# Where the modulation weights are weighed: out of the first attention, into the products around it

## The chip, the cores and the metric
The kernel runs on one core of one Trainium2 chip. The metric is the device time of one execution in microseconds (us). TensorE (PE) multiplies, VectorE (DVE) and ScalarE (ACT) work elementwise, GpSimd (POOL) and SyncE (SP) mostly issue transfers. Each engine takes its instructions strictly in the order in which its program has them, and waits on semaphores that others raise.

## The reference, cut to what matters
Two blocks follow one another over 256 tokens of 1024 channels. The first has two layers. Each layer draws six vectors from a conditioning vector, and these scale, shift and gate its two halves:

```
silu_c = silu(c)
mod_l  = split(silu_c @ w_mod[i] + b_mod[i], 6)      # w_mod[i]: 1024 x 6144
u_l    = modulate(rms_norm(h_lat, norm_mix_pre[i]), mod_l[0], mod_l[1])
y_l    = differential_attention(u_l, u_c, ...)        # layer 0; a Hyena mixer in layer 1
h_lat  = h_lat + mod_l[2] * rms_norm(y_l, norm_mix_post[i])
v      = modulate(rms_norm(h_lat, norm_mlp_pre[i]), mod_l[3], mod_l[4])
h_lat  = h_lat + mod_l[5] * rms_norm(squared_relu_mlp(v, ...), norm_mlp_post[i])
```

All is float32. The second block (a mixer with four branches, a mixture of 16 experts) isn't touched by the change.

## The kernel before, in words
All large weights come as one stream of chunks of 1 MB (128 x 2048 float32), in an order that `weight_stream` writes out. Chunk i goes through slot i mod 3 of a ring (`RING = 3`):

- SP loads `raw` (L483) when the slot's previous chunk has been worked off by DVE (`lo_ready`).
- A chunk of a product is split into a high and a low part so that three fast matmuls give float32 accuracy. ACT writes `whi` (L1091, `split` of the scalar block) once PE has used the slot's previous chunk (`chunk_used`), and DVE writes `wlo` (L1514). PE waits for it in `weights_ready` and multiplies in `tiles` or `by_token` (L526 to L528, L581 to L583).
- A chunk of modulation weights (`w_mod`) isn't multiplied by PE. DVE weighs it (`weigh`, L1526): eight dependent instructions sum the eight row groups, each times its entry of silu(c), into `macc`. PE then sums over partitions with a vector of ones (`modulation`, L592) into one fixed place of PSUM, and DVE drains that into `modv` (L1538). Before a modulation PE waits for the drain of the one before it (`mod_drained`).

Every engine walks the stream in the same order. At chunk i ACT and DVE split or weigh chunk i + 3; DVE does so first and then drains chunk i, if it is a modulation chunk:

```
for i, g, q in items(I_QKV, I_ATT):
    split(i + RING)
    if g is None:
        modulation(i, q)
        continue
    if 1 <= g <= 8:
        rope(g - 1)
```

In the key products (g = 0 to 3, latent and context tokens, twice the matmuls) and the query products (g = 4 to 7) DVE also rotates the result of the product before (`rope`, L1635 to L1638). The value products are g = 8 to 11. ACT first copies a product out of PSUM (L1154, L1156, L1159), then splits.

Of 96 pairs of modulation columns, 16 tiles are made at the start, and 40 chunks of two tiles each come in the stream: one behind each of the 12 query, key and value products, 8 in a row for the attention (`ATT_MODS`), one behind every second product of both halves of the first MLP (8 + 8), and 4 in the second half of the second MLP.

The attention goes through 16 units u (8 heads, 2 halves of the queries). PE computes scores (L695), DVE the maximum (L1670, L1671), ACT the exponentials (L1170), DVE normalises and subtracts (`combine`, L1679 to L1683), PE transposes (L703), ACT copies (L1188), PE multiplies by the values (L711, every second unit). At every even u DVE additionally splits or weighs one chunk and drains one modulation. Behind it come the output product (`out_rows("post0", I_AO)`), the first MLP, the Hyena mixer with its output product (`out_rows("post1", I_HO)`) and the second MLP.

Of the kernel before, what the change touches and what calls it, by code (L numbers as in the profile page):

```python
# [51 lines left out]
U0, V0, GATE0, REC0, Q0, KV0, NSAG0, XD0, MG0 = 0, 512, 1024, 1536, 2048, 2560, 3328, 3352, 3864  # L52


ATT_MODS = 8
START_TILES = 16


def weight_stream():

    def cols(a, n):
        return tuple(range(a, a + n))

    def mat(name, lead, c0):
        return (name, lead, 0, D, cols(c0, 256))

    def down(name, lead, c0):
        return (name, lead, 0, MIX, cols(c0, 512))

    def mlp(layer):  # L70
        return [mat("w_mlp_in", (layer,), 256 * j) for j in range(16)] + \
            [("w_mlp_out", (layer,), D * g, D, cols(256 * m, 256)) for m in range(4) for g in range(4)]

    out = [mat("attn_w_qkv", (0,), c0 + 256 * j) for c0 in (D, 0, 2 * D) for j in range(4)]
    out += [mat("attn_w_out", (0,), 256 * j) for j in range(4)]
    out += mlp(0)
    out += [mat("hy_w_in", (0,), c0 + 256 * j) for c0 in (2 * D, D, 0) for j in range(4)]
    out += [mat("hy_w_out", (0,), 256 * j) for j in range(4)]
    out += mlp(1)
    kv = lambda n: cols(KV0 + 128 * n, 128)  # L80
    qcol = lambda j: cols(Q0 + 64 * j, 64) + cols(Q0 + 256 + 64 * j, 64)
    for c in [kv(0) + kv(1), kv(2) + kv(4), qcol(0) + qcol(1), qcol(2) + qcol(3), kv(3) + kv(5), cols(NSAG0, 24)]:
        out.append(("w_in_2", (0,), 0, D, c))
    for c0 in (REC0, REC0 + 256, GATE0, GATE0 + 256, XD0, XD0 + 256, V0, V0 + 256, U0, U0 + 256):
        out.append(mat("w_in_2", (0,), c0))
    for n in BRANCH_ORDER:
        out += [mat("w_in_2", (0,), MG0 + D * n + 256 * j) for j in range(4)]
        out += [down("w_branch_2", (0, n), 512 * j) for j in range(2)]
    out += [mat("w_out_2", (0,), 256 * j) for j in range(4)]
    gate = lambda e: [mat("moe_w_gate_2", (0, e), 256 * j) for j in range(2)]  # L90
    upx = lambda e: [mat("moe_w_up_2", (0, e), 256 * j) for j in range(2)]
    dnx = lambda e: [down("moe_w_down_2", (0, e), 512 * j) for j in range(2)]
    out += gate(0) + upx(0)
    for e in range(1, EXPERTS):
        out += gate(e) + dnx(e - 1) + upx(e)
    out += dnx(EXPERTS - 1)


    after = {w: 1 for w in range(12)}
    after[11] += ATT_MODS  # L100
    after.update({16 + w: 1 for w in range(1, 16, 2)})
    after.update({32 + w: 1 for w in range(1, 16, 2)})
    after.update({80 + w: 1 for w in range(2, 16, 4)})
    stream, at, mods = [], [], []
    for w, entry in enumerate(out):
        at.append(len(stream))
        stream.append(entry)
        for _ in range(after.get(w, 0)):
            layer, tile = divmod(2 * len(mods) + START_TILES, 48)
            mods.append(len(stream))  # L110
            stream.append(mat("w_mod", (layer,), P * tile))
    assert 2 * len(mods) + START_TILES == 96
    return stream, at, mods
# [4 lines left out]

I_QKV, I_AO, I_MLP0, I_HY, I_HO, I_MLP1, I_PROJ, I_BR, I_WO, I_MOE = (AT[w] for w in (0, 12, 16, 48, 60, 64, 96, 112, 136, 140))
I_OUT0, I_OUT1 = AT[32], AT[80]  # L120
I_ATT = I_AO - ATT_MODS


def items(first, last):

    g = 0
    for i in range(first, last):
        if i in MODS:
            yield i, None, MODS.index(i)
        else:  # L130
            yield i, g, None
            g += 1


def weights_up_to(i):
# [89 lines left out]
def program(nc, A, out):  # L225
# [78 lines left out]
    with stack:  # L304
# [216 lines left out]
        def _(pe):  # L521
# [19 lines left out]
            def weights_ready(i, n=None, step=0):  # L541
                pe.wait_ge(s("lo_ready"), up(i + 1, n, step))
# [121 lines left out]
                src = kbuf[:, 2 * r:2 * r + 2, T:2 * T] if r < 4 else qbuf[:, 2 * (r - 4):2 * (r - 4) + 2, :]  # L664
                mm(ps[:, 4 + r % 2, :], rot, src, start=True, stop=True).then_inc(s("roped"), 1)

            for i, g, q in items(I_QKV, I_ATT):
                if g is None:
                    modulation(i, q)
                    continue  # L670
                b = 2 * (g % 2)
                if g >= 2:
                    pe.wait_ge(s("qkv_drained"), g - 1)
                weights_ready(i)
                if g < 4:

                    ins = tiles(i, lambda m, x_i: ps[:, b + m, (1 - x_i) * T:(2 - x_i) * T], [lat, con_x],
                                x_wait=("x", "ctx") if g == 0 else None)
                elif g < 8:
                    ins = tiles(i, lambda m, _: ps[:, b, m * T:(m + 1) * T], [lat])  # L680
                else:
                    ins = by_token(i, lambda tt: ps[:, b + tt // 2, (tt % 2) * 256:(tt % 2) * 256 + 256], [con_x, lat])
                used(ins)
                if 1 <= g <= 8:
                    rope(g - 1)
                if 7 <= g <= 9:
                    filter_layer(g - 7)
# [46 lines left out]
            for u in range(2 * HEADS + 4):  # L734
                if u < 2 * HEADS:
                    scores(u)
                if 2 <= u <= 2 * HEADS + 1:
                    turn_weights(u - 2)
                if u == 2 * HEADS + 1:
                    for hd in range(6):  # L740
                        sum_head_squares(hd)
                if u >= 5 and u % 2:
                    values((u - 5) // 2)
                if u % 2 == 0 and u < 2 * HEADS:
                    modulation(I_ATT + u // 2, MODS.index(I_ATT + u // 2))
            sum_head_squares(6)
            sum_head_squares(7).then_inc(s("o_sumsq"), 1)
            idle_work(3, 8)
# [6 lines left out]

            def out_rows(tag, i0, xs=(uhi, ulo), x_wait=None):

                for g in range(4):
                    weights_ready(i0 + g)
                    used(tiles(i0 + g, lambda m, _: ps[:, g, m * T:(m + 1) * T], [xs], x_wait=x_wait if g == 0 else None))  # L760
                sum_squares(tag, 4)

            idle_work(3, 6)
# [317 lines left out]
        def _(act):  # L1081
# [62 lines left out]
            for dst, src in [(zfeat[0:33, :], A["zfeat"]), (fw1[0:33, :], A["hy_filt_w1"]), (fw2[0:HD], A["hy_filt_w2"]),  # L1144
                             (fpar[0:HD, :], A["fpar"])]:
                act.dma_start(dst, src).then_inc(s("filter_loaded"), 16)
            for i, g, q in items(I_QKV, I_ATT):
                if g is None:
                    split(i + RING)
                    continue  # L1150
                b = 2 * (g % 2)
                product(i)
                if g < 4:
                    ins = fn(kbuf[:, 2 * g:2 * g + 2, :], ps[:, b:b + 2, :], ACT.Copy)  # L1154
                elif g < 8:
                    ins = fn(qbuf[:, 2 * (g - 4):2 * (g - 4) + 2, :], ps[:, b, :].rearrange("p (m t) -> p m t", m=2), ACT.Copy)  # L1156
                else:
                    v0 = (g - 8) * 256
                    ins = fn(vbuf[:, :, v0:v0 + 256], ps[:, b:b + 2, :].rearrange("p b (t c) -> p (b t) c", t=2), ACT.Copy)  # L1159
                ins.then_inc(s("qkv_drained"), 1)  # L1160
                split(i + RING)
                if 7 <= g <= 9:
                    filter_sin(g - 7)
# [16 lines left out]
            for u in range(2 * HEADS + 4):  # L1180
                if u < 2 * HEADS:
                    exps(u)
                if 2 <= u <= 2 * HEADS + 1:
                    v = u - 2
                    act.wait_ge(s("att_turned"), v + 1)
                    if v >= 4:
                        act.wait_ge(s("o_ready"), v // 2 - 1)
                    fn(atb[:, (v // 2) % 2, :, (v % 2) * P:(v % 2 + 1) * P], ps[:, 4 + v % 2, :].rearrange("p (k q) -> p k q", k=4),  # L1188
                       ACT.Copy).then_inc(s("att_copied"), 1)
                if u % 2 == 0 and u < 2 * HEADS:  # L1190
                    split(I_ATT + u // 2 + RING)
                if u >= 5 and u % 2:
                    hd = (u - 5) // 2
                    act.wait_ge(s("o_ready"), hd + 1)
# [6 lines left out]

            def take_rows(tag, i0, bias=None):

                for g in range(4):
                    product(i0 + g)
                    dst = slice(2 * g, 2 * g + 2)
                    if bias is None:
                        src = ps[:, g, :].rearrange("p (m t) -> p m t", m=2)
# [2 lines left out]
                    else:  # L1211
# [2 lines left out]
                            fn(y[:, 2 * g + m, :], ps[:, g, m * T:(m + 1) * T], ACT.Identity, bias=b)  # L1214
                            ins = fn(sq[:, 2 * g + m, :], ps[:, g, m * T:(m + 1) * T], ACT.Square, bias=b)
                        ins.then_inc(s("squares"), 1)
                    split(i0 + g + RING)

            take_rows("post0", I_AO)
            root("post0", 4)  # L1220
# [280 lines left out]
        def _(dve):  # L1501
# [152 lines left out]
                chain(stt(a, r, -c2, a, ALU.mult, ALU.add))  # L1654
                ts(a, a, top, -top, ALU.min, ALU.max).then_inc(s("filter_arg"), 1)

            for i, g, q in items(I_QKV, I_ATT):
                split(i + RING)
                if g is None:
                    modulation(i, q)  # L1660
# [3 lines that stand above are left out]
                if 7 <= g <= 9:  # L1664
                    filter_argument(g - 7)
# [24 lines left out]
            for u in range(2 * HEADS + 1):  # L1690
                if u < 2 * HEADS:
                    max_of(u)
                if u:
                    combine(u - 1)
                if u % 2 == 0 and u < 2 * HEADS:
                    split(I_ATT + u // 2 + RING)
                    modulation(I_ATT + u // 2, MODS.index(I_ATT + u // 2))
            modulated(I_AO)
            gate_of(2, pcol("mix_post", 0, 8), 0, 2)
            scale_of(3, pcol("mlp_pre", 0, 8), 0, 4)  # L1700
# [16 lines left out]
                if c:  # L1717
                    low_heads(c - 1)
            low_heads(3)
            for g in range(4):  # L1720
                split(I_AO + g + RING)
            postnorm("post0", 2)

            def low_squared(tag, g, c, n=None, step=0):
# [82 lines left out]
                if g in (6, 7):  # L1807
                    taps_of(1, g - 6)
            gate_of(6, pcol("mix_post", 8, 8), 1, 2)
            scale_of(3, pcol("mlp_pre", 8, 8), 1, 4)  # L1810
            dve.wait_ge(s("spec_stored"), 4)
            for half in range(2):
                a = slice(half * 512, half * 512 + 512)
# [17 lines left out]
                a = slice(4 * half, 4 * half + 4)  # L1831
                tt(hv[:, a, :], hv[:, a, :], hx0[:, a, :], ALU.mult).then_inc(s("normed"), 1)
            low("hy", hv, uhi, ulo)
            for g in range(4):
                split(I_HO + g + RING)
            postnorm("post1", 6)
            mlp(1, "mlp1", I_MLP1)

# [396 lines left out]
```

## Time and profile before

| what | value |
|---|---|
| time, median of 3 runs | 1939.43 us (1939.19 to 1945.26) |
| the profiled execution | 1944.3 us, span 1942.5 us |
| PE busy | 1816.0 us, 93% of the span |
| DVE busy | 1174.5 us, 60% |
| ACT busy | 750.6 us, 39% |
| mean granted TensorE clock | 0.961 |

Slices of the page's second part are 48.6 us long. PE is at 9 tenths or more in nearly all of them; the first, and slices 5 and 6 with the attention, stand at 6. Start-to-start distances matter more than durations: matmuls overlap, and successive vector instructions overlap by some 0.08 us.

### The profile page before, as it was taken

The page shows a single profiled execution, that of the slowest core. Times are in us where ns is not written, and L with a number is a line of the kernel's source. Part 1 is how long each engine was busy: PE and PEld are TensorE (multiplying, and loading weights), DVE is VectorE, ACT ScalarE, POOL GpSimd, SP SyncE. Part 2 cuts the span into 40 slices and gives each one's busy share as a digit, 9 for nine tenths or more (in the row PEclk, how much of TensorE's full clock was granted, in tenths as well). Part 3 has the DMA queues.
Part 4 walks back from the last instruction along what each step waited for, and adds up shares of the span by engine and source line. Part 5 has one row for each costly group of instructions (what it writes and reads, how often), then busy time and mean ns, then how long its engine had stood idle before and what let it go on. Part 6 is the DMA issues. An engine that isn't in the chain of part 4 may idle for free.

```text
span 1942.5 us, 32746 instructions
## 1 busy us (share of the span) xinstructions
PE 1816.0 (93%) x13650; PEld 1705.9 (88%) x13650; DVE 1174.5 (60%) x1550; ACT 750.6 (39%) x851; POOL 10.9 (1%) x24
## 2 busy tenths in 40 slices
PE   6899669999998999999999999989999999999996
PEld 6889447899987768999989988889899999999996
DVE  6677883677767575455544667645365555555654
ACT  1222353454333324653323554423334334343332
POOL 0000000000000000000100000000000000000000
PEclk8899788999999999999989999998899999999998
DMA  8255421366763212455634432332255455554541
GB/s 315 93 197 194 152 94 58 113 247 243 265 248 130 87 66 87 155 191 210 245 127 152 174 131 93 116 140 89 98 184 184 183 183 184 181 186 177 190 174 63
DMA packets 43580, 310.74 MB, mean 160 GB/s; under 512 B 5239, under 2 KB 5624, under 8 KB 6952
## 3 DMA queue, kind: packets, MB, share of 16 engines
q1 hardware_dynamic: 41904, 302.80, 42.9%
q0 software_dynamic: 1200, 5.58, 0.9%
q8 instruction: 66, 1.08, 0.2%
q10 hardware_dynamic: 392, 1.12, 0.2%
q14 instruction: 18, 0.15, 0.0%
HBM read 308.44 MB, written 1.05 MB: 159 GB/s over the span
## 4 chain that ended last, share of the span: by engine, by line
PE 80%; DVE 13%; ACT 3%; issue 2%; DMA 1%; ACTq 0%; SPq 0%; DVEq 0%
PE ps L526 22%; PE ps L528 22%; PE ps L527 22%; DVE macc L1526 3%; DVE wlo L1514 2%; PE ps L599 2%; ACT whi L1091 2%; PE ps L645 1%; PE ps L581 1%; PE ps L583 1%; PE ps L582 1%; PE ps L632 1%; DVE y L1569 1%; DVE small L1670 1%; PE ps L893 1%
## 5 line engine op out<-in xcount | busy, mean ns | idle before, releaser
L1514 DVE TENSOR_TENSOR wlo<-raw,whi 128x2048 fp32r<-128x2048 f32 x237 | 542.4, 2291 | 403.2 <-ACT whi L1091 401.9
L526 PE MATMUL ps<-uhi,whi 128*128 128x256 f32 x2496 | 716.4, 287 | 16.7 <-DVE ulo L1556 6.0
L527 PE MATMUL ps<-uhi,wlo 128*128 128x256 f32 x2496 | 709.0, 284 | 0.0
L528 PE MATMUL ps<-ulo,whi 128*128 128x256 f32 x2496 | 708.6, 284 | 0.0
L1091 ACT ACTIVATE whi<-raw 128x2048 fp32r<-128x2048 f32 x237 | 452.3, 1911 | 382.4 <-PE ps L528 362.2
L526 PEld LDWEIGHTS ps<-uhi,whi 128*128 128x128 f32 x2496 | 481.7, 193 | 27.3 <-issue 19.4
L527 PEld LDWEIGHTS ps<-uhi,wlo 128*128 128x128 f32 x2496 | 482.0, 193 | 0.9 <-issue 0.7
L528 PEld LDWEIGHTS ps<-ulo,whi 128*128 128x128 f32 x2496 | 481.6, 193 | 0.0
L526 PE MATMUL ps<-ehi,whi 128*128 128x256 f32 x512 | 144.7, 283 | 5.7 <-DVE elo L2136 5.7
L526 PE MATMUL ps<-hid_hi,whi 128*128 128x256 f32 x512 | 144.9, 283 | 1.6 <-ACTq L1252 1.6
L527 PE MATMUL ps<-ehi,wlo 128*128 128x256 f32 x512 | 144.4, 282 | 0.0
L528 PE MATMUL ps<-elo,whi 128*128 128x256 f32 x512 | 144.3, 282 | 0.0
L528 PE MATMUL ps<-hid_lo,whi 128*128 128x256 f32 x512 | 143.9, 281 | 0.0
L527 PE MATMUL ps<-hid_hi,wlo 128*128 128x256 f32 x512 | 143.8, 281 | 0.0
L1526 DVE SCALAR_TENSOR_TENSOR macc<-raw,csil,macc 128x256 f32<-128x256 f32 x280 | 135.8, 485 | 10.0
L526 PEld LDWEIGHTS ps<-ehi,whi 128*128 128x128 f32 x512 | 97.1, 190 | 5.9 <-DVE elo L2136 5.9
L526 PEld LDWEIGHTS ps<-hid_hi,whi 128*128 128x128 f32 x512 | 96.5, 189 | 2.4 <-ACTq L1252 2.4
L527 PEld LDWEIGHTS ps<-ehi,wlo 128*128 128x128 f32 x512 | 97.2, 190 | 0.0
L528 PEld LDWEIGHTS ps<-elo,whi 128*128 128x128 f32 x512 | 97.1, 190 | 0.0
L527 PEld LDWEIGHTS ps<-hid_hi,wlo 128*128 128x128 f32 x512 | 96.5, 189 | 0.0
L528 PEld LDWEIGHTS ps<-hid_lo,whi 128*128 128x128 f32 x512 | 96.4, 188 | 0.0
L539 PE MATMUL ps<-con 128*128 128x256 f32 x346 | 80.3, 389 | 1.2 <-ACTq L1228 1.2
(354 smaller groups left out, 2057.2 us busy)
## 6 DMA issues: line engine op xcount, KB each, us to landing
raw<-weights_in SPq DMA_DIRECT2D x277, 1024.0 KB, 4.8
mstart<-mod_start_in SPq DMA_DIRECT2D x4, 2048.0 KB, 19.8
w1c<-cmp_w_in POOLq DMA_DIRECT2D x1, 2048.0 KB, 15.3
h<-x_in SPq DMA_DIRECT2D x1, 1024.0 KB, 7.9
ctx<-ctx_in SPq DMA_DIRECT2D x1, 1024.0 KB, 18.6
y<-decay_in ACTq DMA_DIRECT2D x1, 1024.0 KB, 4.7
out<-y SPq DMA_DIRECT2D x4, 256.0 KB, 2.5
conb<-const_b_in POOLq DMA_DIRECT2D x1, 656.0 KB, 7.0
```

The lines of the kernel that those rows point to most:

```text
L526: mm(o, w0, x0, start=first, stop=False, **kw)
L527: mm(o, w1, x0, start=False, stop=False, **kw)
L528: return mm(o, w0, x1, start=False, stop=last, **kw)
L539: mm(ps[:, bank, 0:T], ones, ccol("cos"), start=True, stop=True)
L581: mm(o, a0, w0, start=k == 0, stop=False)
L582: mm(o, a0, w1, start=False, stop=False)
L583: ins = mm(o, a1, w0, start=False, stop=k == KT - 1)
L599: ins = mm(ps[:, bank, 0:T], ones, src[:, k, :], start=k == 0, stop=k == KT - 1)
L632: ins = mm(ps[:, b + k, :], dft[:, t0, (2 * kind + k) * P:(2 * kind + k + 1) * P], (tapf if kind else taps)[:, t0, :], start=t0 == 0, stop ...
L1091: fn(whi[:, sl, :], raw[:, sl, :], ACT.Copy).then_inc(s("hi_ready"), 1)
L1514: tt(wlo[:, sl, :], raw[:, sl, :], f32(whi[:, sl, :]), ALU.subtract).then_inc(s("lo_ready"), 1)
L1526: ins = ts(acc, w, c, None, ALU.mult) if k == 0 else stt(acc, w, c, acc, ALU.mult, ALU.add)
```

## The change
The eight chunks no longer lie in the attention. The order of the stream becomes: two modulation chunks behind each of the four key products, one behind query products 0 and 2 (none behind 1 and 3), one behind each value product; the first half of the first MLP keeps its eight; its second half has 11 in place of 8 (behind w = 1, 2, 3, 5, 6, 7, 9, 10, 11, 13, 14 of 0 to 15); and three lie behind the first three of the Hyena mixer's four output products. The count stays 40. The attention's loops lose the split, the weighing and the modulation. The scale for the second MLP is computed behind the Hyena output products, since its last vectors are now made there.

```diff
-    after = {w: 1 for w in range(12)}
-    after[11] += ATT_MODS
+    after = {0: 2, 1: 2, 2: 2, 3: 2, 4: 1, 6: 1, 8: 1, 9: 1, 10: 1, 11: 1}
     after.update({16 + w: 1 for w in range(1, 16, 2)})
-    after.update({32 + w: 1 for w in range(1, 16, 2)})
+    after.update({32 + w: 1 for w in range(1, 15) if w % 4})
+    after.update({60 + w: 1 for w in range(3)})
...
+def out_items(i0):
+
+    return items(i0, AT[AT.index(i0) + 3] + 1)
...
-            for i, g, q in items(I_QKV, I_ATT):        # PE, ACT and DVE
+            for i, g, q in items(I_QKV, I_AO):
...
-                if u % 2 == 0 and u < 2 * HEADS:       # PE, in the attention
-                    modulation(I_ATT + u // 2, MODS.index(I_ATT + u // 2))
...
-                if u % 2 == 0 and u < 2 * HEADS:       # ACT, in the attention
-                    split(I_ATT + u // 2 + RING)
...
-                if u % 2 == 0 and u < 2 * HEADS:       # DVE, in the attention
-                    split(I_ATT + u // 2 + RING)
-                    modulation(I_ATT + u // 2, MODS.index(I_ATT + u // 2))
...
-            scale_of(3, pcol("mlp_pre", 8, 8), 1, 4)
             dve.wait_ge(s("spec_stored"), 4)
...
-            for g in range(4):
-                split(I_HO + g + RING)
+            for i, g, q in out_items(I_HO):
+                split(i + RING)
+                if g is None:
+                    modulation(i, q)
+            modulated(I_MLP1)
+            scale_of(3, pcol("mlp_pre", 8, 8), 1, 4)
             postnorm("post1", 6)
```

PE's and ACT's loops over the output products go over `out_items` in the same way.

## Rows read from the trace of the kernel before

**Rows 1.** The page, part 4: the chain that ended last, by engine.
```profile
PE 80%; DVE 13%; ACT 3%; issue 2%; DMA 1%; ACTq 0%; SPq 0%; DVEq 0%
```
**Rows 2.** Busy time by stretch: us, PE, PEld, DVE, ACT, POOL, granted clock, DMA.
```profile
82.30:121.00 38.70, 38.70 (x314) 37.26 (x313) 22.95 (x39) 9.72 (x7) 0.00 (x0) 1.00 0.51 195
121.00:153.00 32.00, 29.78 (x219) 26.08 (x219) 30.90 (x52) 11.34 (x9) 0.00 (x0) 1.00 0.64 230
153.00:202.10 49.10, 49.10 (x403) 47.44 (x404) 35.17 (x70) 9.82 (x9) 0.00 (x0) 1.00 0.53 189
...
210.80:293.60 82.80, 53.89 (x199) 31.84 (x199) 73.80 (x148) 39.16 (x94) 0.00 (x0) 0.79 0.32 114
293.60:317.50 23.90, 22.94 (x81) 15.07 (x81) 7.35 (x12) 6.27 (x12) 0.00 (x0) 0.79 0.00 1
...
461.50:560.10 98.60, 97.27 (x815) 96.57 (x814) 67.35 (x90) 35.73 (x26) 0.00 (x0) 1.00 0.71 261
725.50:748.90 23.40, 23.38 (x194) 23.37 (x195) 7.96 (x4) 10.18 (x16) 0.00 (x0) 1.00 0.25 90
```
**Rows 3.** Timeline, ACT behind the first key product: start us, us, what.
```profile
82.46 1.02 ACT L1154 ACTIVATE kbuf<-ps 128x1024 f32<-128x1024 f32 x1 [8.47 <-PE ps L528]
83.38 1.90 ACT L1091 ACTIVATE whi<-raw 128x2048 fp32r<-128x2048 f32 x1
```
**Rows 4.** Timeline, DVE behind the second key product.
```profile
94.40 0.35 DVE L1526 TENSOR_SCALAR macc<-raw,csil 128x256 f32<-128x256 f32 x1 [5.59 <-PE ps L528]
...
98.31 0.68 DVE L1635 TENSOR_TENSOR sq<-ps,con 128x512 f32<-128x512 f32 x1
...
100.24 2.29 DVE L1514 TENSOR_TENSOR wlo<-raw,whi 128x2048 fp32r<-128x2048 f32 x1
102.44 0.15 DVE L1538 TENSOR_TENSOR modv<-ps,par 128x2 f32<-128x2 f32 x1
```
**Rows 5.** Timeline, PE between the second and the third key product.
```profile
94.12 1.02 PE L665 MATMUL ps<-kbuf,con 128*128 128x512 f32 x2
94.98 0.50 PE L592 MATMUL ps<-con,macc 128*128 128x1 f32 x4
```
**Rows 6.** PE alone by stretch, behind 4.77 us of idling: us, PE, clock.
```profile
72.07:75.75 3.68, 3.68 (x18) 0.56 0.08 21
```
**Rows 7.** Timeline, DVE in the attention.
```profile
222.35 0.35 DVE L1526 TENSOR_SCALAR macc<-raw,csil 128x256 f32<-128x256 f32 x1
...
226.32 1.21 DVE L1670 TENSOR_REDUCE small<-ps 128x2 f32<-128x1024 f32 x1
...
229.43 1.22 DVE L1670 TENSOR_REDUCE small<-ps 128x2 f32<-128x1024 f32 x1
...
232.53 0.35 DVE L1526 TENSOR_SCALAR macc<-raw,csil 128x256 f32<-128x256 f32 x1
```
**Rows 8.** Timeline, PE in the attention, at half and at full clock.
```profile
251.63 2.08 PE L695 MATMUL ps<-kbuf,qbuf 64*128 64x512 f32 x4
253.64 1.12 PE L703 MATMUL ps<-con,ebuf 128*128 128x128 f32 x4
...
263.24 0.66 PE L703 MATMUL ps<-con,ebuf 128*128 128x128 f32 x4 [1.05 <-DVE ebuf L1683]
263.73 1.89 PE L711 MATMUL ps<-atb,vbuf 128*128 128x256 f32 x8
265.55 1.13 PE L695 MATMUL ps<-kbuf,qbuf 64*128 64x512 f32 x4
```
**Rows 9.** The page, part 6: issues of chunks, KB, median us to landing.
```profile
raw<-weights_in SPq DMA_DIRECT2D x277, 1024.0 KB, 4.8
```
**Rows 10.** Timeline, DVE at the first MLP's end.
```profile
563.25 4.49 DVE L1514 TENSOR_TENSOR wlo<-raw,whi 128x2048 fp32r<-128x2048 f32 x2 [4.49 <-ACT whi L1091]
...
568.05 1.75 DVE L1575 RECIPROCAL rstd<-std 128x256 f32<-128x256 f32 x1
```
**Rows 11.** Waits of PE, 82.3 to 153: for whom, us in total, times, longest.
```profile
PE ps L592 <- DVE modv L1538: 2.2, 4, 0.8
```

More of the change, by code:

```diff
@@ L52 @@
 U0, V0, GATE0, REC0, Q0, KV0, NSAG0, XD0, MG0 = 0, 512, 1024, 1536, 2048, 2560, 3328, 3352, 3864
-ATT_MODS = 8
 START_TILES = 16
@@ L120 @@
 I_OUT0, I_OUT1 = AT[32], AT[80]
-I_ATT = I_AO - ATT_MODS
 def items(first, last):
@@ L756, in out_rows @@
             def out_rows(tag, i0, xs=(uhi, ulo), x_wait=None):
-                for g in range(4):
-                    weights_ready(i0 + g)
-                    used(tiles(i0 + g, lambda m, _: ps[:, g, m * T:(m + 1) * T], [xs], x_wait=x_wait if g == 0 else None))
+                for i, g, q in out_items(i0):
+                    if g is None:
+                        modulation(i, q)
+                        continue
+                    weights_ready(i)
+                    used(tiles(i, lambda m, _: ps[:, g, m * T:(m + 1) * T], [xs], x_wait=x_wait if g == 0 else None))
                 sum_squares(tag, 4)
@@ L1146, in _ @@
                 act.dma_start(dst, src).then_inc(s("filter_loaded"), 16)
-            for i, g, q in items(I_QKV, I_ATT):
+            for i, g, q in items(I_QKV, I_AO):
                 if g is None:
@@ L1202, in take_rows @@
             def take_rows(tag, i0, bias=None):
-                for g in range(4):
-                    product(i0 + g)
+                for i, g, q in out_items(i0):
+                    if g is None:
+                        split(i + RING)
+                        continue
+                    product(i)
                     dst = slice(2 * g, 2 * g + 2)
@@ L1216, in take_rows @@
                         ins.then_inc(s("squares"), 1)
-                    split(i0 + g + RING)
+                    split(i + RING)
             take_rows("post0", I_AO)
@@ L1655, in filter_argument @@
                 ts(a, a, top, -top, ALU.min, ALU.max).then_inc(s("filter_arg"), 1)
-            for i, g, q in items(I_QKV, I_ATT):
+            for i, g, q in items(I_QKV, I_AO):
                 split(i + RING)
@@ L1719, in _ @@
             low_heads(3)
-            for g in range(4):
-                split(I_AO + g + RING)
+            for i, g, q in out_items(I_AO):
+                split(i + RING)
             postnorm("post0", 2)
@@ L1833, in _ @@
             low("hy", hv, uhi, ulo)
-            for g in range(4):
-                split(I_HO + g + RING)
+            for i, g, q in out_items(I_HO):
+                split(i + RING)
+                if g is None:
+                    modulation(i, q)
+            modulated(I_MLP1)
+            scale_of(3, pcol("mlp_pre", 8, 8), 1, 4)
             postnorm("post1", 6)
```

## The prediction

> **What bounds the kernel now.** I read the chain of waits first: PE holds 80% of it and DVE 13% [rows 1], so a change to DVE's work counts only where DVE is in that 13%. The table by stretch says where. In the key products (82.3 to 121.0) PE is busy for all of 38.7 us and DVE for 22.95: PE bounds, and DVE has room. In the query products DVE has 30.90 of 32.00: DVE bounds. In the value products PE again has 49.1 of 49.1. In the attention (210.8 to 293.6) DVE has 73.80 of 82.80 and PE 53.89, at a mean granted clock of 0.79. In the second half of the first MLP and in the Hyena output products PE is busy throughout [rows 2]. So there is something to win in the attention and the query products, and all room that is used elsewhere must be room in time, not only in busy share.
>
> **The attention, -29.4 us.** A pair of units lasts 222.35 to 232.53 = 10.2 us; 3.97 of it is the weighing with its drain, the rest two rounds of 3.11 (226.32 to 229.43) of maximum and combine. The last three even units hold a split in place of the weighing, which the stretch's 82.80 includes [rows 2, 7]. Without these, DVE alone would need 3.11 a unit. What is late next is PE: in a unit with values the chain from the end of a combine is transposes 0.49, values 1.82, scores 1.13 (by starts 263.24, 263.73, 265.55) and 0.1 of passing on, 3.55 [rows 8]; in the other units it is under 2. So a unit costs (3.11 + 3.55)/2 = 3.33. I count 8.3 us from the first maximum to the end of the second combine (two rounds, and 2 us because nothing is ahead yet and PE computes scores at half clock, 2.08 in place of 1.13), 13 units of 3.33, and a last combine of 1.8: 53.4 against 82.8. Bounds: 13 x 3.11 gives 50.5; PE at half clock throughout is a rival below. At the attention's start, DVE and ACT have two splits in place of two weighings and a wait: -0.7. Behind it PE has a clock of 0.79 [rows 2], its low part at the start; it arrives warm now, which saves some of the first transposes and sums: -1.5 (0 to -2).
>
> **The key products, +40.5 us.** This is the step that decides. Write t = 0 for the end of a key product W, with m, m' and the next product W' behind it. The ring has three slots, so W' takes the slot of W: it can be split only when W is done, where before it lay two slots ahead and was split during W. And PE does m' only when m has been drained, and W' only behind m'. DVE's order at these chunks is: lo part of W' (while standing at W), rope, weighing of the chunk three behind m (while standing at m), drain of m. So the gap is: ACT notices and copies 0.16 + 0.92 (82.46 to 83.38), splits 1.90 [rows 3], then DVE 0.03 + 2.20 of lo part (100.24 to 102.44), 1.93 of rope (98.31 to 100.24), 3.91 of weighing (94.40 to 98.31), 0.15 of drain [rows 4], then 0.05 to PE and 0.44 for m' [rows 5]. That is 11.7 us, and 9.8 behind the first product, which has no rope. Before, the gap was 0.86 + 0.44 = 1.3 of rope and one modulation [rows 5], and 0.4 behind the first. The loss is 9.35 + 3 x 10.4 = 40.5. Nothing hides it: PE has no other work in its order there. A lower bound is what splitting alone costs (rival 1); an upper one, waits of transfers beside it, I see no row for, as the chunks are loaded long before.
>
> **The clock behind these gaps, +5.8 us.** After 4.77 us of idling PE started a product at a mean clock of 0.56 and had 18 records in 3.68 us, 0.204 each; dense ones come every 38.7/314 = 0.123 [rows 2, 6]. That is 1.46 us, four times over behind gaps twice as long. Bounds: 0, and half a product more each (4 x 2.8).
> The Trainium skill, on its page "TensorE: Matmul & The Clock Gate" (HAM oscillation — how this bites in real kernels), tells of a loop in which each tile's wait lets the clock fall again so that every tile starts slow, and prices it at half of the throttled time. By that, the row's 3.68 us would cost 1.84, and the four gaps 7.4 in place of 5.8; this trace has one such restart at a product, not a series.
>
> **The query and value products, -4.2 us.** From the first query product on, PE has products of 11.4/2 = 5.7 (a value product: 49.1 less 0.86 of rope, 1.1 of filter layers and 1.3 of modulations, by 4), four ropes of 0.86, two modulations, one filter layer: 27.8 in place of 32.0 [rows 2, 5]. With no weighing behind the second and fourth, DVE finishes each lo part 1.7 to 3.6 us before PE asks for it. The value products keep one modulation each and their 49.1.
>
> **The second half of the first MLP, +2.8 us.** Groups of four products go from two modulations to three, three times. With a modulation behind each product PE's round is 5.7 + 0.44; DVE's is 2.20 + 3.91 + 0.1 = 6.2 [rows 4], 0.2 too late. In the next round the transfer comes in: it is issued when the weighing ends (4.0), lands 4.8 to 5.0 later [rows 9], ACT takes 1.9 and DVE 2.2 and the drain, so that the modulation waits until 13.3 where PE is ready at 12.5. A group costs 0.44 + 0.2 + 0.8 = 1.5 more; three give 4.5, the last piece (behind w = 13 and 14) 0.65. At the end one split is left in place of two, and the reciprocal that waits behind both lo parts (563.25 to 568.05) comes 2.3 earlier [rows 10]. Bounds: 0 (DVE's busy share there is 67 of 98.6, so an average has room) to 6.
>
> **The Hyena output products, +2.3 us.** Three modulations at 0.44, and the same two stalls of 0.2 and 0.8, on 23.4 us [rows 2]. Before the convolution 0.2 of DVE work leaves, and comes back behind the products. POOL's and the later transfers wait for counts of chunks used, which move with the stream; nothing of them is near the end of the chain.
>
> **The sum.** 40.5 + 5.8 - 29.4 - 0.7 - 1.5 - 4.2 + 2.8 + 2.3 = +15.6. The profiled execution took 1944.3, so it would take 1959.9; the median of the runs is 4.9 lower, 1939.4, and becomes 1955.0.
>
> **Rivals.**
> 1. The drain isn't on the way, only the split of W' is (if PE could do m' and go on, or DVE drained before it weighed). Gaps are then 5.3 + 0.44 = 5.7, the loss 5.3 + 3 x 4.4 = 18.5 in place of 40.5, and the sum is -6.4: 1933, faster. For it: the weighing and the drain take nothing from PE's room before. Against it: PE's wait for the drain of the modulation before, and DVE's written order, in which the drain of m stands behind the weighing; in the key and query products of now PE's modulations already wait 2.2 us, four times, for exactly that drain [rows 11]. It decides if the second modulation of a pair starts under 6 us behind a key product. Chance 0.08.
> 2. PE stays at 1.2 GHz in the attention. Then a pair costs PE 2 x (2.0 + 0.91) + 2.9 = 8.7 [rows 8], 4.36 a unit, 13 x 1.03 more: 1968. For it: the clock is 0.79 now. Against it: PE then has no idle time, and after some 5 busy us the records went back to full clock (2.08 becomes 1.13). Chance 0.08.
> The Trainium skill's same page (A second HAM failure mode: psum-queue depth-cycling) describes short idle times between groups of matmuls that let the clock swing; by it this rival would be likelier than I put it.
> 3. The stalls are where I have them but smaller beside them: no cost of clock, attention at 3.11 a unit. That is -8.7: 1946. Chance 0.12.
> 4. The clock stays low for all of each product behind a gap: 96 matmuls of a key product at 0.08 more are 7.8, less the 1.5 counted, three times, and half of that for the first query product: +21, 1976. The start of the kernel has such a long slow stretch, though with matmuls of two columns. Chance 0.04.
>
> **How the numbers follow.** My forecast has 0.68. Its own range is 1948 to 1961 from the bounds of the clock (-6 to +5), of the attention (-3) and of the MLP (-3 to +3). Some 5.8 us (0.3%) is what a measurement can tell from none. Faster: rival 1, 0.08. Within 0.3%: a third of rival 3 and a little of my own, 0.07. Slower: 0.85. The range for 8 in 10 is 1945 to 1963: it takes in rival 3 and leaves out 1, 2 and 4.
>
> **What would show it.** In the key products PE waits four times for DVE's drain (L592 behind L1538), some 9 to 11 us each, 82.3 to the first query product lasts about 85 us instead of 38.7, with the clock down behind each gap. The attention's maxima follow every 3.1 to 3.6 us, from the first to the last combine some 53 us. The query products take about 28. I am wrong if the modulations of a pair follow closely, or if the attention stays above 60 us.

## The result, and the profile after

The changed kernel takes 1963.57 us (median of 4 runs, 1959.06 to 1964.7), the kernel before beside it 1941.78 (1939.19 to 1945.26): ratio 1.0098, 95% interval 1.0078 to 1.0118, slower by some 19 us by this ratio and by 21.8 in the medians. The profiled execution took 1964.62 us against 1944.3, spans 1962.6 and 1942.5: +20.1. The forecast was +15.6.

The page of after: line, busy us and share; then slices of 49 us.

```profile
PE 1810.4 (92%) x13650; PEld 1705.5 (87%) x13650; DVE 1176.0 (60%) x1550; ACT 750.1 (38%) x851; POOL 10.9 (1%) x24
...
PE   6757968999999898999999999999999999999996
...
PE 79%; DVE 13%; ACT 4%; issue 2%; DMA 2%; ACTq 0%; SPq 0%; DVEq 0%
```

The shares say nearly nothing: DVE's busy time is the same to 1.5 us, and the chain has the shares of [rows 1] to within a point. The loss sits in slices 2 to 4 (7, 5, 7). The waits of PE from 64 to 250 us (for whom, us in total, times, longest) name it:

```profile
PE ps L595 <- DVE modv L1543: 38.7, 4, 9.9
```

L595 is the modulation (L592 before) and L1543 its drain (L1538 before). Before, from 82.3 to 153 us, it was 2.2 us [rows 11]. The stretches show the exchange (columns as in rows 2): the key products, the query products, the value products, the attention, its tail, and the first MLP's second half.

```profile
82.20:169.00 86.80, 48.09 (x328) 46.32 (x326) 41.21 (x76) 11.28 (x8) 0.00 (x0) 0.76 0.37 135
169.00:199.90 30.90, 30.90 (x214) 28.32 (x214) 20.43 (x28) 10.73 (x9) 0.00 (x0) 0.91 0.56 200
199.90:249.00 49.10, 49.10 (x404) 47.44 (x402) 32.49 (x60) 11.79 (x11) 0.00 (x0) 1.00 0.47 175
257.00:310.00 53.00, 36.26 (x164) 19.61 (x164) 48.67 (x96) 33.73 (x91) 0.00 (x0) 0.94 0.08 33
310.00:333.20 23.20, 22.18 (x86) 14.91 (x86) 7.42 (x12) 6.19 (x11) 0.00 (x0) 0.85 0.00 1
474.00:570.00 96.00, 91.69 (x755) 89.78 (x754) 73.62 (x110) 32.21 (x24) 0.00 (x0) 1.00 0.75 277
```

The key products take 86.8 us in place of 38.7 [rows 2], and PE works in only 48.1 of them; the attention takes 53.0 in place of 82.8. Inside a gap, ACT and DVE do one thing after another. This is the timeline behind the second key product (start us, us, what, idle time before and who ended it):

```profile
106.42 0.50 PE L595 MATMUL ps<-con,macc 128*128 128x1 f32 x4
...
106.68 1.90 ACT L1095 ACTIVATE whi<-raw 128x2048 fp32r<-128x2048 f32 x1
108.61 2.29 DVE L1519 TENSOR_TENSOR wlo<-raw,whi 128x2048 fp32r<-128x2048 f32 x1 [11.86 <-ACT whi L1095]
110.82 0.68 DVE L1640 TENSOR_TENSOR sq<-ps,con 128x512 f32<-128x512 f32 x1
...
112.75 0.35 DVE L1531 TENSOR_SCALAR macc<-raw,csil 128x256 f32<-128x256 f32 x1
113.13 3.61 DVE L1531 SCALAR_TENSOR_TENSOR macc<-raw,csil,macc 128x256 f32<-128x256 f32 x7
116.65 0.15 DVE L1543 TENSOR_TENSOR modv<-ps,par 128x2 f32<-128x2 f32 x1
116.86 1.01 PE L595 MATMUL ps<-con,macc 128*128 128x1 f32 x4 [9.94 <-DVE modv L1543]
```

The order is the predicted one: high part, low part, rope, weighing, drain, second modulation. Behind a gap PE works at half clock, 0.50 to begin with. The stretches just behind the four gaps, and once further on (columns as in rows 2, the clock third from the end):

```profile
92.40:96.00 3.60, 3.60 (x18) 3.60 (x19) 3.10 (x7) 0.00 (x0) 0.00 (x0) 0.50 0.81 296
96.00:105.50 9.50, 9.50 (x81) 9.50 (x81) 0.71 (x3) 0.00 (x0) 0.00 (x0) 0.99 0.31 110
117.70:123.00 5.30, 5.30 (x26) 5.30 (x26) 3.82 (x9) 0.00 (x0) 0.00 (x0) 0.50 0.51 198
...
143.90:148.50 4.60, 4.60 (x27) 4.60 (x28) 3.82 (x9) 0.00 (x0) 0.00 (x0) 0.63 0.64 228
169.10:175.00 5.90, 5.90 (x30) 5.90 (x31) 2.36 (x2) 1.91 (x1) 0.00 (x0) 0.53 0.65 194
```

Once the attention is under way, its maxima follow every 3.11 us, then 3.11 and 3.63 in turn, since PE is late by 0.44 at every second one. DVE's timeline (the lines between these are left out):

```profile
265.22 1.22 DVE L1675 TENSOR_REDUCE small<-ps 128x2 f32<-128x1024 f32 x1
...
268.33 1.22 DVE L1675 TENSOR_REDUCE small<-ps 128x2 f32<-128x1024 f32 x1
...
271.44 1.22 DVE L1675 TENSOR_REDUCE small<-ps 128x2 f32<-128x1024 f32 x1
...
275.06 1.23 DVE L1675 TENSOR_REDUCE small<-ps 128x2 f32<-128x1024 f32 x1 [0.44 <-PE ps L698]
```

For the comparisons below I cut each trace at fixed instructions: the reciprocal of the context's norm (A), the first maximum of the attention (B), and the reciprocals behind the attention (C), behind its output products (D), before (E) and behind (F) the first MLP, before the Hyena mixer (G), behind its output products (H), and the last one (Z). A comes at 61.3 to 67.2 us from one execution to the next, with the same program ahead of it (why, the last section shows). So single times differ by some 5 us before the change comes into play, and stretches are counted from A. The sum of after against before: A to B +46.3, B to C -30.0, C to D -1.6, E to F +4.3, F to G -1.1, G to H +2.2, H to Z +0.2: +20.2 in all, to rounding.

### The profile page after: what moved, and what is told of

Same layout as the page of the kernel before. It is cut to its first block, busy times and chain, and to the rows that moved or that the text cites. A ratio compares the mean times of both kernels' runs of the same rounds, so it can differ in the third digit from the quotient of the medians.

```text
span 1962.6 us, 32747 instructions
## 1 busy us (share of the span) xinstructions
PE 1810.4 (92%) x13650; PEld 1705.5 (87%) x13650; DVE 1176.0 (60%) x1550; ACT 750.1 (38%) x851; POOL 10.9 (1%) x24
## 4 chain that ended last, share of the span: by engine, by line
PE 79%; DVE 13%; ACT 4%; issue 2%; DMA 2%; ACTq 0%; SPq 0%; DVEq 0%
PE ps L529 22%; PE ps L530 21%; PE ps L531 21%; DVE macc L1531 2%; DVE wlo L1519 2%; ACT whi L1095 2%; PE ps L602 1%; PE ps L648 1%; PE ps L584 1%; PE ps L586 1%; PE ps L585 1%; DMA raw<-weights_in 1%; PE ps L635 1%; DVE y L1574 1%; PE ps L897 1%
## 6 DMA issues: line engine op xcount, KB each, us to landing
ctx<-ctx_in SPq DMA_DIRECT2D x1, 1024.0 KB, 18.3
```

## Experiments

In the table, "chunks" are the modulation chunks in the query/key/value loop, the attention's output products, the halves of the first MLP, the Hyena output products and the second MLP. Ratios are to the kernel before on the same chip; before ran 1942.42 us (11 runs) beside e1 to e4 and 1942.8 (11 runs) beside e5 to e8.

| kernel | chunks | median us | ratio (interval) | A to B | B to C | C to D | E to F |
|---|---|---|---|---|---|---|---|
| before | 12, 0 (8 in the attention), 8 + 8, 0, 4 | 1941.78 | 1 | 144.6 | 95.5 | 39.0 | 212.7 |
| after | 14, 0, 8 + 11, 3, 4 | 1963.57 | 1.0098 (1.0078 to 1.0118) | 190.9 | 65.5 | 37.3 | 217.1 |
| e1_drain_first | as after | 1955.6 | 1.0067 (1.0054 to 1.008) | 176.9 | 65.4 | 39.0 | 217.0 |
| e2_warm | as after | 1959.81 | 1.0087 (1.0073 to 1.0101) | 185.7 | 63.8 | 37.3 | 217.7 |
| e7_warm_full | as after | 1957.73 | 1.0073 (1.0048 to 1.0099) | 181.5 | 65.5 | 38.9 | 217.0 |
| e4_pairs_value | as after | 1957.68 | 1.0077 (1.0063 to 1.0091) | 185.8 | 63.8 | 37.3 | 217.4 |
| e3_one_each | 12, 0, 8 + 13, 3, 4 | 1922.14 | 0.9904 (0.9879 to 0.9929) | 145.1 | 63.8 | 35.7 | 224.5 |
| e5_spread | 12, 3, 8 + 10, 3, 4 | 1914.76 | 0.9861 (0.9847 to 0.9876) | 144.0 | 63.8 | 41.9 | 216.1 |
| e6_spread_drain_first | as e5 | 1917.69 | 0.9867 (0.9845 to 0.989) | 142.6 | 63.8 | 42.6 | 214.8 |
| e8_query_relief | 10, 3, 8 + 12, 3, 4 | 1919.67 | 0.988 (0.9866 to 0.9895) | 139.7 | 65.5 | 40.4 | 219.5 |

**Is the drain on the way?** My theory: PE's second modulation waits for DVE's drain of the first, which stands behind the weighing. Rival 1 of the prediction: only the split is waited for. e1 moves the drain ahead of the weighing.

```diff
             for i, g, q in items(I_QKV, I_AO):
-                split(i + RING)
                 if g is None:
                     modulation(i, q)
+                    split(i + RING)
                     continue
+                split(i + RING)
```

> The changed kernel with DVE's order turned round at the modulation chunks of the first projections: it drains modulation m first and weighs the chunk three places on afterwards. My theory (PE's second modulation of a pair waits for a drain that stands behind a weighing): each of the four waits of 8.9 to 9.9 us behind a key product loses one weighing, 3.9 us, so the kernel gets 15.6 us faster than the changed one (some +4 against the one before), and with shorter gaps perhaps 1 to 2 us of slow clock less. Rival (only the splitting of the next key product in a ring of three slots is waited for, and the drain costs nothing): the waits stay and the time stays within 1 us of the changed kernel.

Measured: A to B -14.0 against after, where 15.6 was expected. PE's waits for the drain, 64 to 250 us, fall from 38.7 to this:

```profile
PE ps L595 <- DVE modv L1543: 23.1, 4, 6.0
```

And behind the second key product the drain now stands right behind the rope:

```profile
102.34 2.29 DVE L1519 TENSOR_TENSOR wlo<-raw,whi 128x2048 fp32r<-128x2048 f32 x1 [9.98 <-ACT whi L1095]
...
106.48 0.15 DVE L1543 TENSOR_TENSOR modv<-ps,par 128x2 f32<-128x2 f32 x1
...
106.69 1.01 PE L595 MATMUL ps<-con,macc 128*128 128x1 f32 x4 [6.04 <-DVE modv L1543]
```

The wait shrank by the 3.9 us of the weighing, four times, 15.6 us. So the drain is on the way, and the rest of the gap is split, low part and rope. Of the 15.6 the start of the key products took 1.1 back, the product ahead of the first gap running slower (11.3 us against 10.2), and the products behind the gaps 0.5: the shorter gaps did not spare the slow clock. In the medians only 8.0 of the 14 us show, and the intervals of the two ratios just touch. The profiled execution loses 8.0 us again where the program is unchanged: C to D 1.7, G to H 3.1, H to Z 3.3. In each of the three e1 has a stretch more, or a longer one, at half clock than after has (the last section shows it from G on); whether that comes in every execution of e1 stays open.

**What does the clock cost?** e2 and e7 let PE run idle matmuls between the modulations of a pair: 18 in e2; in e7 19 for the first pair and 22 for the others (each is two records in the trace).

```diff
                 if g is None:
+                    if i - 1 in MODS:
+                        idle_work(6, 18)          # e7: 19 if i == 2 else 22
```

> The changed kernel with 18 matmuls of constants (8.2 us at full clock) put on PE between the two modulations of each pair, inside the waits of 8.9 to 9.9 us. Theory of the clock (8.3 us of the loss are key and query products at half clock behind the gaps, 1.8 us the second modulations at half clock): the gaps stay as long, the products behind them return to 11.4 and 5.7 us, and the kernel is 9 to 10 us faster than the changed one. Rival (the products behind the gaps are slow for another reason, such as transfers, or the padding overruns the gap): no gain, or up to 3 us lost.

> The changed kernel with PE filled by idle matmuls between the two modulations of a pair to about 8.7 us behind the first key product and 10.0 behind the three others (the first filling was 8.0). Theory (8.3 us of the loss is the half clock of the products behind the gaps, and 1.8 the second modulation at half clock): 9 to 10 us faster than the changed kernel, the attention starts 46.2 - 10 = 36 us later than before. Rivals: the clock falls whatever fills the gap, then no more than the 5.2 us of the first filling; or the filling runs past the drain and gives back 1 to 2 us of it.

e2 gave 5.2 us from A to B, half of what I expected, and e7 gave 9.4. The waits for the drain are 7.2 us (4, longest 2.1) in e2 and 1.6 (4, longest 0.6) in e7. So 2 us of idling were left in e2 in front of three products (in front of the first of the four 1.0), and this is what PE did behind the second key product:

```profile
105.03 8.02 PE L542 MATMUL ps<-con 128*128 128x256 f32 x36
115.11 0.61 PE L595 MATMUL ps<-con,macc 128*128 128x1 f32 x4 [2.07 <-DVE modv L1545]
...
116.74 0.28 PE L529 MATMUL ps<-uhi,whi 128*128 128x256 f32 x1
...
117.11 0.41 PE L529 MATMUL ps<-uhi,whi 128*128 128x256 f32 x1
```

The starts go from 0.12 apart to 0.21, 1.5 us into the product: the clock fell although PE was already busy again. With the idling down to 0.6 us it doesn't. The stretches behind the second and third key product in e2, and then in e7, set to the same places of the products, which start 2.8 and 4.3 us earlier there:

```profile
115.50:118.90 3.40, 3.40 (x23) 3.40 (x24) 2.86 (x7) 0.00 (x0) 0.00 (x0) 0.73 0.73 267
140.00:143.40 3.40, 3.40 (x20) 3.40 (x21) 2.62 (x6) 0.00 (x0) 0.00 (x0) 0.64 0.68 236
```

```profile
112.71:116.11 3.40, 3.40 (x30) 3.40 (x30) 2.85 (x7) 0.00 (x0) 0.00 (x0) 1.00 0.77 270
135.72:139.12 3.40, 3.40 (x29) 3.40 (x30) 2.62 (x6) 0.00 (x0) 0.00 (x0) 1.00 0.75 229
```

The products behind the gaps take 11.5 and 5.9 us in e7, as before the change. So 9.4 of the 46.3 us are the half clock behind the gaps, the slower second modulations (0.87 us at half clock, 0.46 in e7) included. The medians show it less surely, 3.8 us for e2 and 5.8 for e7: e7's runs spread from 1949 to 1963, and its interval overlaps that of after.

**Is it the key products, or any pair?** e4 puts the pairs behind the value products, which have no rope.

```diff
-    after = {0: 2, 1: 2, 2: 2, 3: 2, 4: 1, 6: 1, 8: 1, 9: 1, 10: 1, 11: 1}
+    after = {0: 1, 1: 1, 2: 1, 3: 1, 4: 1, 6: 1, 8: 2, 9: 2, 10: 2, 11: 2}
```

> The changed kernel with the four pairs behind the value products instead of the key products, which get one modulation each. Theory (a pair makes the next product take the slot of the one in front of it, wherever it stands): the gaps move. Behind value products 0 to 2 PE waits for copy, split, lo part, filter arguments or rope, weighing and drain: 13.6, 11.7 and 9.8 us in place of 1.5, 1.1 and 0.5, with slow clock behind, and the last pair costs 1.7 us at the attention's start; the key products return to their 38.7 us. In sum some 9 us faster than the changed kernel, since three gaps remain of four. Rival (it is the double work of the key products, latent and context, with which the pairs don't go together): no such gaps, and 45 us faster.

A to B is 5.1 us shorter than in after, the medians differ by 5.9 (with overlapping intervals), where I expected 9. The key products are back at 38.70 us of PE in 38.70, and the waits are nearly as long as in after, now at the value products:

```profile
PE ps L595 <- DVE modv L1543: 38.4, 5, 11.5
```

I had left out what DVE does instead of the rope there: the arguments of the filter's sines (L1655 to L1660), 2.3 us between low part and weighing. Behind the second value product:

```profile
192.26 2.29 DVE L1519 TENSOR_TENSOR wlo<-raw,whi 128x2048 fp32r<-128x2048 f32 x1 [12.81 <-ACT whi L1095]
194.47 0.53 DVE L1655 TENSOR_SCALAR y<-ps,y 64x256 f32<-64x256 f32 x1
...
196.79 0.34 DVE L1531 TENSOR_SCALAR macc<-raw,csil 128x256 f32<-128x256 f32 x1
```

It is the pair that costs, in both places where it was tried: two chunks in a row leave PE nothing to do for the time that DVE takes for a split, a weighing and a drain in line.

**Without pairs.** e3 leaves one chunk behind each of the 12 products and gives the two others to the first MLP.

```diff
-    after = {0: 2, 1: 2, 2: 2, 3: 2, 4: 1, 6: 1, 8: 1, 9: 1, 10: 1, 11: 1}
+    after = {w: 1 for w in range(12)}
...
-    after.update({32 + w: 1 for w in range(1, 15) if w % 4})
+    after.update({32 + w: 1 for w in range(1, 14)})
```

> No modulation chunk in the attention, as in the changed kernel, but none in pairs either: one behind each of the twelve projections as before the change, 13 in place of 11 behind the products of the first MLP's second half (all of w = 1 to 13), three behind the Hyena output products. Theory (the attention's gain of some 32 us is real and the pairs are all of the loss): against the kernel before -32 from attention and its ends, +5.6 in the MLP (13 rounds of 6.55 us in place of 5.7 and 0.44 at every second, less 2.3 at its end), +2.8 in the Hyena output, -1.5 ahead of the Hyena mixer: -25 us, some 1917. Rival (much of the attention's gain is given back wherever the eight chunks go, as VectorE becomes the bound of the MLP): a run of 13 weighings costs 15 us or more, and the kernel is within 15 us of the one before.

It is 20 us faster than before, where 25 was forecast. A to B is back to 145.1 (before: 144.6), and the attention keeps its whole gain (95.5 to 63.8). The row of its attention answers to the one of after:

```profile
206.40:260.00 53.60, 36.84 (x168) 20.11 (x168) 49.02 (x98) 33.78 (x91) 0.00 (x0) 0.94 0.09 32
```

But its 13 chunks in the MLP's half cost 11.8 us, where I expected 5.6 and the rival 15 or more. PE waits there nine times for the drain, 430 to 545 us:

```profile
PE ps L595 <- DVE modv L1543: 7.8, 9, 2.4
```

The longest of these waits also costs clock. It ends at 501.25 us, and 1.9 us later, in the middle of a product, PE falls to half clock (the wait, and the stretch behind it):

```profile
501.25 0.61 PE L595 MATMUL ps<-con,macc 128*128 128x1 f32 x4 [2.36 <-DVE modv L1543]
...
503.16:506.57 3.41, 3.41 (x18) 3.41 (x18) 2.10 (x5) 1.91 (x1) 0.00 (x0) 0.50 0.85 286
```

In these 3.4 us PE starts a matmul every 0.21 us in place of every 0.12, so some 1.5 of the 11.8 us are the clock.

**Spread further.** e5 moves three of these 13 behind the attention's output products; e6 is e5 with the drain ahead of the split in the query/key/value loop, in both loops of output products and in the second halves of both MLPs; e8 is e5 with two chunks taken from the query products into the MLP's half, and the first MLP's scale computed behind the attention's output products.

```diff
-    after = {w: 1 for w in range(12)}
+    after = {w: 1 for w in range(15)}                      # e8: if w not in (5, 7)
...
-    after.update({32 + w: 1 for w in range(1, 14)})
+    after.update({32 + w: 1 for w in range(1, 14) if w % 4})      # e8: range(1, 16)
...
             for i, g, q in out_items(I_AO):
                 split(i + RING)
+                if g is None:
+                    modulation(i, q)
```

> 12 modulations in the query/key/value loop, one behind each product; 3 behind the pieces of the attention's output products (w 12 to 14), 8 in the first MLP's first half, 10 in its second half, 3 in the Hyena output products, 4 in the last half before the mixer; none in the attention. Theory (what costs is PE idling for a modulation's drain, one modulation per product idles it not at all): against before +0.45 at the attention's start, -31.7 in the attention, -1.0 in its tail and the output products together, +3.2 in the first MLP's second half (10 modulations in place of 7), -1.1 and +2.2 in the Hyena stages, sum -27.6, so about 1915, 6 us below the kernel with 13 modulations in the MLP's second half. Rival: the output products' 3 modulations cost as much there as 3 do in the MLP's half; then the time is that kernel's, 1921 to 1922.

> As e5_spread, but in every loop of products VectorE drains the waiting modulation before it splits and weighs the next weights. Theory: in the MLP's second half and the Hyena output products PE's short waits for the drain (3.3 us over 7, 0.8 over 2 with the change) go, 1 to 3 us faster than e5_spread. Rival: the splits wait for transfers there, so PE's wait moves to the weighing: no difference within 0.3%.

> As e5_spread, but nothing is weighed behind the first and third query products; the second half of the first MLP takes 2 more (12), and the scale of the first MLP is added up behind the attention's output products. Theory: the query stage gives back 4 us (2 modulations of about 2 us), the MLP's half costs 1.5 to 3 more and 1 to 2 at its end: within 0.3% of e5_spread. Rival: the MLP's half goes by the rate of e3_one_each (11.8 us for 13): then 2 to 4 us slower than e5_spread.

e5 has the lowest median, 1914.76 us, 28 below before and 7 below e3, close to the forecast (1915, and 6 below e3). Part of that is luck: by the stretches from A on, e5 is 25.4 us shorter than before (27.6 forecast) and 3.4 shorter than e3, whose runs spread from 1915 to 1933. And its parts are not all as forecast: E to F is +3.4 against before (3.2 expected), but C to D is +2.9, where I had -1.0 for the attention's tail and the output products together. That is 6.2 more than in e3; 2.6 of the 6.2 are idle matmuls ahead of the products, which ran at half clock in this execution (5.49 us for 12, in e3 2.86). e6 has no wait for a drain left in E to F; its waits in the MLP's second half, 436 to 545 us, are for low parts (and one of 0.9 for ACT):

```profile
PE ps L529 <- DVE wlo L1519: 2.5, 3, 1.0
```

Its trace is shorter than e5's by 1.4 us from A to B, 1.3 from E to F and 0.6 from G to H, as expected, and longer by 0.7 from C to D; but its runs spread from 1911 to 1924, so the time doesn't show a gain. e8 gives back 4.3 us from A to B against e5, as expected, and loses 3.4 in the MLP's half, within the 1.5 to 3 and 1 to 2 expected for it and its end. With B to C +1.7 and C to D -1.5, the stretches that the edit touches are 0.8 us shorter in all. Yet in the medians it is 4.9 us (0.26%) behind e5, inside my 0.3% and past the rival's 2 to 4, and its profiled execution is the longest of its four (1927.15 against 1918.5 to 1919.8). From G to Z, where the program is that of e5, it loses 6.9 us, at the same three places at half clock as e1 (last section). So the medians don't tell the two sides apart.

Five kernels make a series for E to F, against the chunks in the MLP's second half: 8 take 212.7 us, 10 take 216.1, 11 take 217.1, 12 take 219.5, 13 take 224.5. The ninth to eleventh chunk cost 1.5 us each, the twelfth 2.4, the thirteenth 5.0; from 8 to 12 every fourth product at least is free of one, the 13 lie in a row. But the places differ too. The twelfth chunk of e8 lies behind the last product: from the first to the last matmul of the half's products e8 takes 100.9 us, as after does, and its 2.4 us come behind the last matmul (to F 8.4 us in place of 5.9). And of the 7.6 us that the products of e3 take longer than those of after, with two chunks more, 4.5 are waits for the drain and 1.5 the clock.

## Why the prediction was right, and where its sizes were off

- **The gaps in the key products** (forecast 9.35 + 3 x 10.4 = 40.5): from the key product's (or rope's) end to the end of the second modulation 10.25, 12.2, 12.2 and 12.2, 46.8 us against 4.0 before, +42.8. Each piece is in its place and of its length in the trace, and e1 shows one of them on the way by taking it out. Of the 2.3 too few, 1.7 are the second modulation, which runs at half clock after such a wait (0.87 in place of 0.44, four times), 0.3 the gaps of before, 1.22 and 0.36 us by start distances where I had 1.3 and 0.4, and the rest pieces of 0.1.
- **The clock** (5.8): the three key products took 13.1, 14.0 and 13.0 us against 11.5 before, and the first query product 8.3 against 5.8, +8.1. This is the first of the two terms that were mis-sized. I took one restart, that of [rows 6], 1.46 us, for all four. But PE stayed at half clock for 3.4 to 5.7 us behind the four gaps, a loss of 1.5 to 2.5 us each. By the windows shown it is 0.50 x 3.6 + 0.50 x 5.3 + 0.37 x 4.6 + 0.47 x 5.9 = 8.9. The length of the idling doesn't explain it: behind waits of only 5 to 6 us e1 has 3.7 to 6.2 us at half clock and loses 1.6 to 2.7 us each time, and the restart of [rows 6] itself, behind the same 4.8 us of idling, cost 1.1 us more in e1. So one sample was too few; what sets the length stays open. The bound that I gave (half a product more each) held. The Trainium skill's page "TensorE: Matmul & The Clock Gate" (HAM oscillation — how this bites in real kernels) prices such a restart at half of the throttled time and has it at every tile; the trace agrees on both, roughly on the first (18.3 us at half clock cost 8.1) and fully on the second (all four gaps). The 7.4 worked out by the page was nearer than my own 5.8, though it too rested on the 3.68 us of that one restart.
- **The attention** (-29.4): 257.02 to 310.04 = 53.0 against 82.8, -29.8. A pair of units takes 6.74 in place of 10.2, 3.37 a unit where I had 3.33. The start gave 0.6 (forecast 0.7), the tail 1.9 (1.5).
- **The query products** (-4.2): from the first matmul to that of the value products 30.5 us against 32.1 before; less the 2.4 of slow start counted above, -4.0. **The value products**: +0.1.
- **The first MLP's second half** (+2.8): E to F +4.3. This is the second term that was mis-sized, in the cost of a group. From 474 to 580 us PE waits seven times for the drain, 3.3 us in all, the longest 0.7. The groups of four products start at 480.19, 505.76, 531.27 and 556.92 us, so a group takes 25.6; before they started at 465.79, 489.42, 513.02 and 536.62, 23.6. That is 2.0 a group in place of 1.5, and 5.9 in place of 4.5 for three: the two stalls of a group, 0.3 and 0.7 us of waiting, cost 1.6 by start distances, where I had 0.2 + 0.8. The last piece is the 0.7 that I had. The end came 2.0 earlier, not 2.3, and still hangs on a last low part that waits 2.75 us for ACT (it answers to [rows 10]); another 0.2 were won ahead of the half. The end:

```profile
584.58 2.29 DVE L1519 TENSOR_TENSOR wlo<-raw,whi 128x2048 fp32r<-128x2048 f32 x1 [2.75 <-ACT whi L1095]
...
586.99 1.75 DVE L1580 RECIPROCAL rstd<-std 128x256 f32<-128x256 f32 x1
```

- **The Hyena output products** (+2.3): G to H +2.2. Moving the scale behind them gave 1.1 before the mixer, which I had at 0.2.

The misses are, in this order: gaps +2.3, clock +2.3, attention -0.4, its start +0.1 and tail -0.4, query products +0.2, value products +0.1, MLP +1.5, the Hyena stages together -1.2, the unchanged rest +0.1. They sum to +4.6, the difference between 15.6 and 20.2. In the medians it is 1963.57 against a forecast of 1955.0, just past the 1963 at which my wider range ended; 2.4 us of that is that the runs of before came out higher than the three I had started from. So the path and the waits were as predicted. That the total came within 5 us owes something to luck: the clock, the gaps and the MLP cost 6.1 us more than forecast, the attention, its tail and the Hyena stages 2.0 less.

Of the rivals, 1 is refuted: the second modulation starts 9.4 to 11.3 us behind the key product, not under 6, and even with the drain first the pairs leave the kernel slower than before (e1, 1.0067). 2 didn't come: the attention's clock is 0.94. 4 didn't come either: from 96 us on, the first product behind a gap has 0.99, and no product lost more than 2.5 us, where 4 asked for 7.8. 3 is refuted in both parts: keeping the clock up gives back 9.4 us (e7), and a unit takes 3.37, not 3.11.

## What to carry to other kernels

Busy shares say how much room an engine has, not whether the room can be used: here DVE had 16 us free in the key products, and the kernel still lost 48, because ring, single PSUM place and written order put split, weighing and drain in line behind a product. (Of these three only the written order was tried by itself, in e1; a deeper ring or a second place in PSUM was not.) Work that feeds through PE is spread one piece to each product; two in a row cost their whole latency. The same move without pairs (one chunk to each product, three of them behind the attention's output products, 10 in the MLP's half) turned a loss of 19 us into a gain of 28; the count from which a loop of products no longer hides a piece is to be read from a series, not from its average, and in each of its traces one has to look where the added piece lies and what the clock did.

## What the runs showed of the hardware

- Two us of idling, behind 8 us of padding at a granted clock of 1.00, were followed by a fall of the clock, and behind the second key product it fell 1.5 us into the product that followed, not during the idling (e2). The same came without padding: behind a wait of 2.36 us in the MLP of e3, 1.4 us into the product. With 1.0 us (e2, the first gap) and 0.6 us or less (e7) it stayed up.
- Behind idling of 4.8 to 9.9 us the half clock lasted from 3.4 to 6.2 us of the product that followed, with no order by the length of the idling (after and e1).
- The clock's answer to one and the same pause differs between executions. PE by stretch in the Hyena mixer, 135 to 150 us behind G, in the changed kernel; and in e1, which has the same instructions there, with the 15 us that follow (the clock is 1.00 in those of after).

```profile
732.16:747.16 15.00, 11.70 (x71) 10.55 (x71) 8.42 (x13) 2.12 (x2) 0.00 (x0) 1.00 0.01 2
```

```profile
715.50:730.50 15.00, 11.71 (x54) 10.16 (x53) 8.96 (x13) 2.12 (x2) 0.00 (x0) 0.84 0.01 2
...
730.50:745.50 15.00, 14.75 (x116) 14.55 (x116) 9.69 (x18) 6.24 (x10) 0.00 (x0) 0.93 0.34 121
```

PE is busy for 11.7 of 15 us in both, and the clock is 1.00 in one and 0.84, then 0.93, in the other: 0.16 x 15 + 0.07 x 15 = 3.4, about the 3.1 us by which G to H differs. From H to Z e1 has two more such places: 13.7 us at half clock from 1009 us on, where after has 10.2, and 3.4 us from 1152 us on, where after has none. The profiled execution of e8 has all three too.
- Early and late A go with the clock. From 32 to 66 us the granted clock is 0.70 in the three executions in which A comes at 61.3 to 61.9 us (e1, e3, e5), 0.65 in e7 with 63.4, and 0.60 to 0.62 in the six with 65.8 to 67.2, with the same instructions ahead of A.

These differences can carry much of the spread of 3 to 17 us among runs of one kernel, and are why terms of a few us are read from stretches here. Why the clock answers so differently wasn't tried.
